# The final combine of a routed-expert layer: four gather buffers, a first product on ScalarE, a residual held in the output

### What does this kernel compute?

```python
def routed_experts(h, ...):
    ...
    top_v, top_i = lax.top_k(logits, TOP_K)
    probs = jax.nn.softmax(top_v, axis=-1)
    ...
    y = lax.ragged_dot(act, w_down, group_sizes) + b_down[eid_s]
    out = jnp.zeros((T, D), y.dtype).at[tok_s].add(y * w_s[:, None].astype(y.dtype))

def reference(...):
    ...
    x = x + gate_m * rms_norm(mix_out, g_post_mix[l])
    u = rms_norm(x, g_pre_ffn[l]) * (1.0 + scale_f) + shift_f
    f = routed_experts(u, ...)
    x = x + gate_f * rms_norm(f, g_post_ffn[l])
```

### What does the change do?

Gathered rows `c_y`, sums `c_f` and `c_rt` get four buffers. ScalarE makes the first weighted product. The merge stage writes the residual straight into the output tensor; combine neither loads it nor adds it on VectorE, but sends each finished tile from GpSimd as a transfer that adds to what the output holds. GpSimd issues the gathers of tile n, then the accumulating transfer of tile n-3. VectorE no longer sums a whole tile before the next one's finish, but places the small operation between its multiply-adds.

```diff
--- before.py
+++ after.py
@@ -2059,97 +2059,91 @@
 
     with ExitStack() as ctx:
         sb, ps, sem = allocators(nc, ctx)
-        yg = sb("c_y", [P, 2, TOPK, D])
-        x1 = sb("c_x1", [P, 2, D])
+        R = 4
+        yg = sb("c_y", [P, R, TOPK, D])
         row = sb("c_row", [P, D])
-        f = sb("c_f", [P, 2, D])
+        f = sb("c_f", [P, R, D])
         junk = sb("c_junk", [P, D])
-        res = sb("c_res", [P, 2, D])
-        rt = sb("c_rt", [P, 2, 1])
-        small, yin, xin, dl = sem("c_small"), [sem("c_y0"), sem("c_y1")], [sem("c_x0"), sem("c_x1")], sem("c_dl")
-        chain = sem("c_chain")
-        summed, sq, mean, root, done = sem("c_sum"), sem("c_sq"), sem("c_mean"), sem("c_root"), sem("c_done")
-        stored = [sem("c_s0"), sem("c_s1")]
+        rt = sb("c_rt", [P, R, 1])
+        small, yin = sem("c_small"), [sem(f"c_y{i}") for i in range(R)]
+        scaled, chain, summed, sq = sem("c_scaled"), sem("c_chain"), sem("c_sum"), sem("c_sq")
+        mean, root, dl, done = sem("c_mean"), sem("c_root"), sem("c_dl"), sem("c_done")
+        added = [sem(f"c_a{i}") for i in range(R)]
         block = ctx.enter_context(nc.Block())
         od = out[0]
 
         @block.gpsimd
         def _(pool):
-            for t in range(NT):
-                r = t % 2
-                if t >= 2:
-                    pool.wait_ge(summed, t - 1)
-                for k in range(TOPK):
-                    nc.gpsimd.indirect_dma_start(yg[:, r, k, :], None, g.y_d,
-                                                 bass.IndirectOffsetOnAxis(ap=g.pos[:, t * TOPK + k:t * TOPK + k + 1], axis=0)
-                                                 ).then_inc(yin[r], 16)
+            for n in range(NT + 3):
+                if n < NT:
+                    r = n % R
+                    if n >= R:
+                        pool.wait_ge(summed, n - R + 1)
+                    for k in range(TOPK):
+                        c = n * TOPK + k
+                        nc.gpsimd.indirect_dma_start(yg[:, r, k, :], None, g.y_d,
+                                                     bass.IndirectOffsetOnAxis(ap=g.pos[:, c:c + 1], axis=0)
+                                                     ).then_inc(yin[r], 16)
+                if n >= 3:
+                    t = n - 3
+                    pool.wait_ge(done, t + 1)
+                    nc.gpsimd.dma_start(od[t * P:(t + 1) * P, :], f[:, t % R], accum_op=ALU.add).then_inc(added[t % R], 16)
+            for r in range(R):
+                pool.wait_ge(added[r], 16 * NT // R)
 
         @block.sync
         def _(sp):
             sp.dma_start(row[:, :], g.outgain_d[:, D:2 * D].to_broadcast([P, D])).then_inc(small, 16)
-
-            def load(t, r):
-                if not early(t, 2):
-                    sp.wait_ge(done, t - 1)
-                sp.dma_start(x1[:, r], g.x1_d[ds(t * P, P), :]).then_inc(xin[r], 16)
-
-            def store(t, r):
-                sp.wait_ge(done, t + 1)
-                sp.dma_start(od[ds(t * P, P), :], res[:, r]).then_inc(stored[r], 16)
-
-            pipeline(sp, [(load, 0), (store, 1)], NT)
-            for r in range(2):
-                sp.wait_ge(stored[r], 8 * NT)
+            sp.wait_ge(small, 16)
 
         @block.scalar
         def _(act):
             nc.scalar.preload_act_table(ACT.Sqrt)
-            def body(t, r):
-                act.wait_ge(summed, t + 1)
-                if not early(t, 1):
-                    act.wait_ge(sq, t)
-                nc.scalar.activation(junk[:, :], f[:, r], ACT.Square, accum_out=rt[:, r, :]).then_inc(sq, 1)
-                act.wait_ge(mean, t + 1)
-                nc.scalar.activation(rt[:, r, :], rt[:, r, :], ACT.Sqrt).then_inc(root, 1)
-
-            pipeline(act, [(body, 0)], NT)
+            for n in range(NT + 1):
+                if n < NT:
+                    r = n % R
+                    act.wait_ge(yin[r], 64 * (n // R + 1))
+                    if n >= R:
+                        act.wait_ge(added[r], 16 * (n // R))
+                    nc.scalar.activation(f[:, r], yg[:, r, 0, :], ACT.Copy, scale=g.prob[:, n, 0:1]).then_inc(scaled, 1)
+                if n:
+                    t = n - 1
+                    r = t % R
+                    act.wait_ge(summed, t + 1)
+                    if t:
+                        act.wait_ge(sq, t)
+                    nc.scalar.activation(junk[:, :], f[:, r], ACT.Square, accum_out=rt[:, r, :]).then_inc(sq, 1)
+                    act.wait_ge(mean, t + 1)
+                    nc.scalar.activation(rt[:, r, :], rt[:, r, :], ACT.Sqrt).then_inc(root, 1)
 
         @block.vector
         def _(dve):
             dve.wait_ge(small, 16)
-
-            def total(t, r):
-
-                dve.wait_ge(yin[r], (t - r) * 32 + 64)
-                if not early(t, 2):
-                    dve.wait_ge(done, t - 1)
-                for k in range(TOPK):
-                    weight = g.prob[:, ds(t, 1), k:k + 1].rearrange("p a b -> p (a b)")
-                    if k == 0:
-                        ins = nc.vector.tensor_scalar(f[:, r], yg[:, r, 0, :], weight, None, ALU.mult)
-                    else:
-                        ins = nc.vector.scalar_tensor_tensor(out=f[:, r], in0=yg[:, r, k, :], scalar=weight, in1=f[:, r],
-                                                             op0=ALU.mult, op1=ALU.add)
-                    if k < TOPK - 1:
-                        ins.then_inc(chain, 1)
-                        dve.wait_ge(chain, t * (TOPK - 1) + (k + 1))
-                ins.then_inc(summed, 1)
-
-            def finish(t, r):
-                dve.wait_ge(sq, t + 1)
-                nc.vector.tensor_scalar(rt[:, r, :], rt[:, r, :], 1.0 / D, EPS, ALU.mult, ALU.add).then_inc(mean, 1)
-                dve.wait_ge(root, t + 1)
-                nc.vector.reciprocal(rt[:, r, :], rt[:, r, :]).then_inc(dl, 1)
-                dve.wait_ge(dl, t * 2 + 1)
-                nc.vector.scalar_tensor_tensor(out=f[:, r], in0=f[:, r], scalar=rt[:, r, :], in1=row[:, :],
-                                               op0=ALU.mult, op1=ALU.mult).then_inc(dl, 1)
-                dve.wait_ge(dl, t * 2 + 2)
-                dve.wait_ge(xin[r], (t - r) * 8 + 16)
-                if not early(t, 2):
-                    dve.wait_ge(stored[r], (t - r) * 8)
-                nc.vector.tensor_tensor(res[:, r], x1[:, r], f[:, r], ALU.add).then_inc(done, 1)
-
-            pipeline(dve, [(total, 0), (finish, 1)], NT)
+            for n in range(NT + 1):
+                for k in range(1, TOPK):
+                    if n < NT:
+                        r = n % R
+                        if k == 1:
+                            dve.wait_ge(yin[r], 64 * (n // R + 1))
+                            dve.wait_ge(scaled, n + 1)
+                        else:
+                            dve.wait_ge(chain, n * (TOPK - 2) + (k - 1))
+                        nc.vector.scalar_tensor_tensor(out=f[:, r], in0=yg[:, r, k, :], scalar=g.prob[:, n, k:k + 1],
+                                                       in1=f[:, r], op0=ALU.mult,
+                                                       op1=ALU.add).then_inc(chain if k < TOPK - 1 else summed, 1)
+                    if n and k == 1:
+                        t = n - 1
+                        dve.wait_ge(sq, t + 1)
+                        nc.vector.tensor_scalar(rt[:, t % R, :], rt[:, t % R, :], 1.0 / D, EPS, ALU.mult,
+                                                ALU.add).then_inc(mean, 1)
+                if n:
+                    t = n - 1
+                    r = t % R
+                    dve.wait_ge(root, t + 1)
+                    nc.vector.reciprocal(rt[:, r, :], rt[:, r, :]).then_inc(dl, 1)
+                    dve.wait_ge(dl, t + 1)
+                    nc.vector.scalar_tensor_tensor(out=f[:, r], in0=f[:, r], scalar=rt[:, r, :], in1=row[:, :],
+                                                   op0=ALU.mult, op1=ALU.mult).then_inc(done, 1)
 
 
 def build(nc, a, out):
@@ -2166,7 +2160,7 @@
         g.yt_d = dram("yt_d", [PG * P, T])
         g.o_d = dram("o_d", [T, VW])
         g.mt_d = dram("mt_d", [D, T])
-        g.x1_d = dram("x1_d", [T, D])
+        g.x1_d = out[0]
         g.u2_d = dram("u2_d", [T, D])
         g.tok_d = dram("tok_d", [(SLOTS + 1) * SLOT, 1], I32)
         g.y_d = dram("y_d", [(SLOTS + 1) * SLOT, D])
```

### What does the profiler show before the change?

How to read it: one execution, slowest core, us unless ns; L and a number is a source line. 1 busy time by engine, 2 the same in 40 slices (tenths; PEclk the granted TensorE clock), 3 DMA queues, 4 the chain that set the end, 5 groups by cost and what they waited for, 6 DMA issues and landing times. The chain is left out here.

```text
span 6447.0 us, 85903 instructions
## 1 busy us (share of the span) xinstructions
PE 5403.6 (84%) x25755; PEld 4344.9 (67%) x25756; DVE 3404.3 (53%) x5592; ACT 2237.4 (35%) x3745; POOL 644.9 (10%) x643
## 2 busy tenths in 40 slices
PE   7699999667887869794599998999998988999970
PEld 2588988546665657673477876777776767887760
DVE  1554000256766754334355557766566586566557
ACT  1411111156766730121233335433234353233331
POOL 0000000011211100002200001100001020000004
PEclk8799999879999989896799999999999999999995
DMA  5212212245535433331355448755357596456358
GB/s 186 72 69 75 73 67 75 81 148 173 181 119 148 173 111 118 119 127 53 109 179 171 168 148 294 249 186 190 125 175 252 177 331 208 149 167 205 132 170 313
DMA packets 692346, 1009.55 MB, mean 157 GB/s; under 512 B 36416, under 2 KB 516909, under 8 KB 682195
## 3 DMA queue, kind: packets, MB, share of 16 engines
q1 hardware_dynamic: 610644, 733.47, 33.7%
q0 software_dynamic: 58208, 231.53, 11.2%
q10 hardware_dynamic: 23328, 42.48, 1.7%
HBM read 771.53 MB, written 235.81 MB: 156 GB/s over the span
## 5 line engine op out<-in xcount | busy, mean ns | idle before, releaser
L1830 DVE TENSOR_TENSOR x_wl<-x_raw,x_wh 128x2048 fp32r<-128x2048 f32 x444 | 1012.2, 2288 | 480.5 <-ACT x_wh L1749 480.5
L1979 PE MATMUL x_psb<-x_wh,x_xh 128*128 128x512 f32 x2592 | 1047.8, 404 | 51.9 <-DVE x_y L1890 30.2
L1982 PE MATMUL x_psb<-x_wh,x_xl 128*128 128x512 f32 x2592 | 1023.8, 395 | 0.0
L1749 ACT CAST x_wh<-x_raw 128x2048 fp32r<-128x2048 f32 x444 | 840.8, 1909 | 508.4 <-PE x_psb L1982 377.1
L1981 PE MATMUL x_psb<-x_wl,x_xh 128*128 128x512 f32 x2268 | 899.3, 397 | 0.0
L1979 PEld LDWEIGHTS x_psb<-x_wh,x_xh 128*128 128x128 f32 x2592 | 496.0, 191 | 169.2 <-DVE x_y L1890 40.3
L1982 PEld LDWEIGHTS x_psb<-x_wh,x_xl 128*128 128x128 f32 x2592 | 495.8, 191 | 106.7
L1979 PE MATMUL x_psb<-x_wh,x_ah 128*128 128x512 f32 x1296 | 531.4, 410 | 35.3 <-DVE x_al L1856 32.5
L1982 PE MATMUL x_psb<-x_wh,x_al 128*128 128x512 f32 x1296 | 517.2, 399 | 0.0
L1981 PEld LDWEIGHTS x_psb<-x_wl,x_xh 128*128 128x128 f32 x2268 | 435.6, 192 | 84.5
L955 DVE TENSOR_REDUCE t_mx<-t_pss 128x1 f32<-128x512 f32 (+3 forms) x640 | 380.8, 608 | 187.5 <-PE t_pss L1011 95.9
(11 more groups left out here) (314 smaller groups left out, 8846.1 us busy)
## 6 DMA issues: line engine op xcount, KB each, us to landing
x_raw<-in_w_gate_up SPq DMA_DIRECT2D x592, 512.0 KB, 5.3
x_raw<-in_w_down SPq DMA_DIRECT2D x296, 512.0 KB, 4.8
y_d<-t_blank SPq DMA_DIRECT2D x8, 12288.0 KB, 57.2
y_d<-x_y ACTq DMA_DIRECT2D x162, 256.0 KB, 5.0
x_brow<-in_b_gate_up POOLq DMA_DIRECT2D x37, 1024.0 KB, 5.8
zt_d<-j_z SPq DMA_DIRECT2D x144, 256.0 KB, 2.1
wm<-in_w_mod SPq DMA_DIRECT2D x12, 2048.0 KB, 8.0
j_raw<-in_w_in POOLq DMA_DIRECT2D x22, 1024.0 KB, 6.2
```

Of the source, the lines that this page charges most:

```text
L1749: nc.scalar.copy(wh[i % RAW][:, :, :], raw[:, i % RAW]).then_inc(whi, 1)
L1830: nc.vector.tensor_tensor(wl[i % RAW][:, :, :], raw[:, i % RAW], wh[i % RAW][:, :, :].bitcast(F32), ALU.subtract).then_inc(wlo, 1)
L1979: nc.tensor.matmul(out, still, wk, start=(k == 0), stop=False)
L1982: ins = nc.tensor.matmul(out, low[:, k, t], wk, start=False, stop=False)
```

### What were the times without the change?

| what | before |
|---|---|
| median of 3 runs | 6452.92 us (6451.55 to 6453.91) |
| the profiled execution's own time | 6450.12 us |
| its span | 6447.0 us |
| PE busy over the span | 84% |
| DVE busy | 53% |
| ACT busy | 35% |
| POOL busy | 10% |
| last work of the experts stage | 6260.7 us |
| first gather issued by combine | 6283.67 us |

### What did the forecast say?

Transfer engines were taken to bound combine's last 164 us; 11 us saved with accumulating at one and a half stores, plus 5 net from tail and bubbles, made 16 us: 6437 us, range 6416 to 6462.

### Did it help?

The edit hardly moved the run time (-0.31%).

Over nine runs each, the changed kernel took 6428.41 us (6423.83 to 6435.15) and the kernel before 6451.55 us (6440.28 to 6454.42): a ratio of 0.9969, 95% interval 0.996 to 0.9979, faster by some 20 us (23.1 us between the two medians). The profiled execution of the changed kernel took 6423.83 us with a span of 6420.0 us.

A forecast was written before the change was run, and what follows sets the result against it.

The forecast's parts named there:

- the bound: In combine, the last 164 us from first gather to end, the transfer engines are the limit, busy almost throughout.
- removing the residual's loads: In combine, the change takes 22 us of residual loads off the transfer engines.
- the price of accumulating: Combine's output transfers also read the destination; each was taken at about one and a half stores, leaving 11 us saved.
- bubbles: Idle gaps of the transfer engines in combine's two-buffer gather loop; removing them was to give 3 to 5 us.
- the tail: After the last gather lands 15.5 us are left; ScalarE's product and GpSimd's issue add about 2 us.
- double price: Case in combine where an accumulating transfer costs two stores: transfer work gains zero, about 8 us saved in sum.
- single price: Case in combine where an accumulating transfer costs one store: transfer work falls from 142 to about 120 us, about 28 saved.
- the transfer term: Combine's saving in transfer work: from 142 to about 120 us if accumulating costs a store, zero if it costs double.
- A deeper ring by itself has little to win but bubbles: In combine's gather loop, two buffers keep almost the same pace, so more buffers alone win only 3 to 5 us.
- busy digits of nine: The profile's busy tenths of the transfer engines in combine, at nine almost throughout, read as the engines being the limit.
- GpSimd's issue: In combine, five transfers a tile at 1.10 us with 0.24 us between: 6.7 us a tile, 107 us in all, below transfers.
- Two more tiles' output work moves into the tail: At combine's end, gathers running three tiles ahead leave two more tiles' output work after the last gather, worth 3 to 5 us.

### Why the prediction's time was right, and which of its steps missed

**The main cause.** The kernel became faster because four gather buffers keep the transfer engines supplied. Four buffers alone, with nothing else of the change but its loop written out, took 6431.28 us (ratio 0.9972, 0.9959 to 0.9984) and shortened combine from 157.7 to 141.7 us; the rest of the change with two gather buffers took 6449.95 us (1.0003, 0.9993 to 1.0012). The changed kernel took 6428.41 us (0.9969).

**The direction, the range and the bound: right.** The forecast was 6437 us, within 6416 to 6462, faster; measured 6428.41 us. Transfers limit the changed kernel, as was said: 7.48 us a tile with the busy share full in the steady part. Taking the product from ScalarE back to VectorE changed nothing (6428.36 us), and plain output transfers in place of the accumulating ones brought a tile to 6.3 us.

**How the time came out near: in part by luck.** Of the 16 us forecast, 11 were to come from removing the residual's loads, less the price of accumulating, which together gave nothing, and 3 to 5 from bubbles, which gave 16.0. The two misses largely cancel. The addition was also loose: 2 us lost in the tail, 3 to 5 gained there and 3 to 5 from bubbles make 4 to 8 us net, where the forecast took 5, and its 8 us at double price and 28 at single price lie 20 apart where the transfer term differs by 22.

**"A deeper ring by itself has little to win but bubbles", worth 3 to 5 us: wrong; this is the step that failed.** It took busy digits of nine for full use. In the kernel before the engines were 95% busy between 6320 and 6390 us and moved 339 GB/s (354 with its loop written out); with four buffers as well they moved 411 GB/s. With two buffers the rate fell to some 240 to 280 GB/s once a tile. Four buffers alone took 16.0 us off combine (157.7 to 141.7).

**The price of an accumulating transfer, taken as one and a half stores: too low, it is two.** The last transfers wrote some 195 GB/s where stores wrote 382 to 419, rows took 300 to 345 ns where plain ones take 159, and with plain output transfers (the residual left out) combine's transfer time fell from 130.3 to 109.1 us, 166 ns for each of 2048 rows. At double price the prediction put the gain in transfer work at zero, and so it is in the sum: without stalls, 12416 plain packets before at 159 ns are 123 us over sixteen engines, and 8320 plain with 2048 doubled are 123 us after. With the product on ScalarE and four buffers in both, loading the residual and storing the result took 6420.67 us (ratio 0.9953, 0.9936 to 0.997) and accumulating 6428.41 us (0.9969, 0.996 to 0.9979). The transfer work that did fall, from 142 to 130 us, was stalls.

**GpSimd's issue, estimated at 6.7 us a tile and below the transfers: right in its place.** By the changed kernel's rows it is some 6.5 us a tile (an estimate: four gathers of 1.08 us, an accumulating transfer of 0.95 and four pauses of 0.30), under the 7.48 us that a tile took. With plain output transfers, whose issue takes 0.58 us, GpSimd issued without a pause at 6.3 us a tile.

**The tail, put at 2 us longer: it was 6.9 us longer,** from 15.4 to 22.3 us after the last gather landed (counted from the first instruction on its tile). The engines' part shrank from 11.4 to 8.4 us. But from VectorE's last instruction to the end it took 13.9 us where it had taken 4.0 us. With plain transfers from GpSimd it was 10.8 us (6396.79 to 6407.6), and with SyncE's stores and four buffers 3.7 us (6428.07 to 6431.7). So some 3 us are the accumulation, and some 7 us come with output transfers issued by GpSimd. The trace shows what these 7 us are: a DRAIN in GpSimd's queue, at the barrier that ends the stage, takes 6.59 us, and it starts only when the last transfer has landed. In the kernel before, GpSimd had nothing to wait for after its last gather, so its DRAIN ran from 6417.5 to 6434.1 us, beside VectorE's last sums, and cost nothing. The two DRAINs of GpSimd (POOLq), the changed kernel's first; "x1" is one instruction, then its ns and its start in us:

```profile
L2060 POOLq DRAIN  x1: 6594/6594/6594, 6412.7 to 6412.7; - x1
...
L2060 POOLq DRAIN  x1: 16595/16595/16595, 6417.5 to 6417.5; - x1
```

**"Two more tiles' output work moves into the tail, worth 3 to 5 us": it did not.** Two output transfers are issued after the last gather lands in either kernel, and 436 packets of 4 KB move there in the changed kernel against 404 before, a quarter of a tile more.

**How 24 us come about.** Before the tail 31.2 us were gained: 163.4 less 15.4 is 148.0 us, and 139.1 less 22.3 is 116.8 us. Four buffers alone account for 16 of the 24.3 us between the two stretches, moving the product off VectorE then for 2 (141.7 to 139.7), accumulating for 0.6 (139.7 to 139.1), which lies below what one trace each can tell. The remaining 5.7 us appear in the trace of the written-out kernel with two buffers (157.7), whose time did not differ from before (0.9998, 0.9989 to 1.0008), so they may be chance.

Not settled: why a packet is held up while the queue is short. The traces show that packets of over 300 ns, 586 in combine before, were 131 with four buffers alone, and not what each waited for.

### What carries over to other kernels?

A transfer share of nine tenths is not full use: compare the rate in fine slices with the best slice, and where it dips once per tile, deepen the buffers of the gathers before taking any traffic out. An accumulating transfer to HBM cost two plain ones here (rows of 4 KB at 325 against 159 ns), which is what a load and a store cost, so it saves VectorE's addition and a buffer, but no transfer time; its price shows as soon as transfers set the pace. Before moving a kernel's last stores to GpSimd, look at the time from the last compute instruction to the end of the span: GpSimd's 6.6 us DRAIN, hidden while another engine stores last, then stands at the end.

### What did the runs show of the hardware that was not expected?

- Output transfers issued by GpSimd end late. After the last packet of the changed kernel (about 6412 us) the span went on for 8.0 us with no transfer and no engine at work, and with plain transfers from GpSimd for 8.0 us too; in the kernel before, with SyncE's stores, for 1.3 us. A DRAIN in GpSimd's queue fills 6594 ns of it in the changed kernel and 6599 ns with plain transfers. It stands at the end of this stage in every trace; where SyncE stored last it was longer (16.6 us in the kernel before) but over before VectorE's last instruction. What it does in this time no row shows.
- GpSimd needs 954 ns to issue an accumulating transfer of 512 KB and 576 ns for a plain one (groups of the changed kernel and of the one with plain transfers), as against 0.35 us for SyncE's store.
- An accumulating transfer can only be issued from GpSimd, by the Trainium skill, page "DMA: Bandwidth & Descriptors", section "SWDGE vs HWDGE vs iDMA"; no run here tries another engine. By that rule a kernel whose last transfers accumulate waits for GpSimd at its end; in the three kernels traced here that did, the DRAIN of 6594 ns stood there.
